# A two-block transformer on one Trainium2 core: MLP up units in pairs by seven half-token products

### What does this kernel compute?

```python
D_FF_2 = 4 * D_MODEL                      # 4096
def rmsnorm_2(x, g):
    y = xf * lax.rsqrt(jnp.mean(xf * xf, axis=-1, keepdims=True) + EPS)
    return (y * g).astype(x.dtype)

def sqrelu_mlp(x, w_up, w_down):          # 1024 x 4096, 4096 x 1024
    return jnp.square(jax.nn.relu(x @ w_up)) @ w_down

# layer 0: recurrent block, then the MLP; then the shared keys and values
# layer 1: attention, then the MLP
h = h + sqrelu_mlp(rmsnorm_2(h, mlp_norm[l]), w_up[l], w_down[l])
```

### Which lines change?

The up weights are still multiplied with the same input, and the down weights with the same hidden values, but both are cut differently.

**Pairs.** The first four up units of each MLP stay as they were. The other 28 are taken in 14 pairs. For a pair, the 1024 input features are cut into two halves of four tiles, the 512 tokens into two halves of 256, and the two units are the two halves of the output. That is a product of two 2 x 2 block matrices. It is computed by seven block products instead of eight (Winograd's form of Strassen's scheme): four sums of weight blocks (S1 to S4, made anew for each pair) are multiplied by token blocks or sums of token blocks (T, made once per MLP), and the results are added up in PSUM and on VectorE. One block product (`half_product`) is 4 x 3 matmuls of 256 columns.

**Down halves.** The hidden features are taken in eight stages of four tiles instead of four quarters of eight. A down unit now holds the weights of two output tiles for four hidden tiles, so `X` gets twice as many additions, each after 4 x 3 matmuls. In a window, four such half units of the stage behind run between the seven block products of a pair. The last stage's eight halves stand at the end.

**Other engines.** VectorE makes the weight sums and the token sums and adds up the block products. ScalarE makes high parts of the sums, copies block products from PSUM and squares. GpSimd makes the low parts of the sums and of two of the four token blocks. The first token sums are made during the last units ahead of the MLP. Some details (addresses, semaphores, helper functions that give slices) are left out here.

```diff
 # TensorE
+            def half_product(bank, wh, wl, xh, xl, fresh=True):
+                for k in range(4):
+                    c = slice(k * P, (k + 1) * P)
+                    m = three(ps[:, bank, 0:HS], wh[:, c], wl[:, c], xh(k), xl(k), fresh and k == 0, k == 3, not fresh)
+                return m
...
+                def window(i, w):
+                    u, q = pair_unit(U0, i, w), pair_at(n, i, w)
...
+                    pe.wait_ge(w_lo_half, u + 1)
+                    if later:
+                        pe.wait_ge(st_c, q * 2)
+                    half_product(BANK_Q, *slot_part(c + 1, 1), *half_of_h(4, 0))
+                    pe.wait_ge(w_lo_half, u + 2)
+                    half_product(BANK_G, *slot_part(c, 1), *tokens(3)).then_inc(w_used, 1)
+                    pe.wait_ge(w_lo_ready, u + 1)
+                    if later:
+                        pe.wait_ge(st_lin, q * 2)
+                    half_product(BANK_R, *slot_part(c + 1, 0), *half_of_h(0, 0)).then_inc(w_used, 1)
+                    pe.wait_ge(w_lo_ready, u + 2)
+                    half_product(BANK_V, *sum_part(w, S1_), *tokens(0)).then_inc(st_mm, 1)
+                    pe.wait_ge(w_lo_half, u + 3)
+                    pe.wait_ge(unit_out, u)
+                    if w % 2 == 0:
+                        pe.wait_ge(lo_ready, i * 8 + (SPLIT[f"mlp{n}"] + 4 + 2 * w))
+                    down(c + 2, 0, 0, y0).then_inc(d_mm, 1)
+                    pe.wait_ge(st_lo, q * 3 + 1)
+                    pe.wait_ge(st_copy, q * 4 + 2)
+                    half_product(BANK_R, *sum_part(w, S2_), *tokens(1), fresh=False).then_inc(st_mm, 1)
...
+                for j in range(4):
+                    unit(U0 + j, U0 + j, ps[:, (U0 + j) % 4, :], Hh, Hl, 8, U0 + j - 3, None if j else SPLIT[f"mlp_in{n}"])
+                    if j == 0:
+                        norm(f"mlp{n}")
+                pe.wait_ge(t_lo_v, 2 * (n + 1))
+                pe.wait_ge(t_lo_g, 2 * (n + 1))
+                for w in range(4):
+                    window(0, w)
...
 # ScalarE, start of the MLP
+                relu(0)
+                act.wait_ge(t_sum, n + 1)
+                for t in (3, 0, 1, 2):
+                    nc.scalar.activation(T_hi[:, t, :, :], T_raw[:, t, :, :], ACT.Copy).then_inc(t_hi, 1)
+                tick(U0 + 1)
+                up_hi(0)
+                relu(1)
+                hi_second(0, 0)
+                hi_unit(0, 0, 1)
+                hi_sum(0, 0, S1_)
+                hi_sum(0, 0, S2_)
+                hi_sum(0, 0, S4_, 2)
+                up_hi(1)
...
 # GpSimd
+            def low_pair(n, U0, i, w):
...
+                eng.wait_ge(w_hi_ready, u + 2)
+                eng.wait_ge(st_sum, q * 4 + 3)
+                nc.gpsimd.tensor_tensor(w_lo[:, s1, S:UNIT], w_raw[:, s1, S:UNIT], f(w_hi[:, s1, S:UNIT]), ALU.subtract).then_inc(w_lo_half, 1)
+                eng.wait_ge(st_sum, q * 4 + 4)
+                nc.gpsimd.tensor_tensor(w_lo[:, s2, S:UNIT], w_raw[:, s2, S:UNIT], f(w_hi[:, s2, S:UNIT]), ALU.subtract).then_inc(w_lo_half, 1)
+                nc.gpsimd.tensor_tensor(w_lo[:, s1, 0:S], w_raw[:, s1, 0:S], f(w_hi[:, s1, 0:S]), ALU.subtract).then_inc(w_lo_ready, 1)
+                for m, o in enumerate((S1_, S2_, S4_, S3_)):
+                    if m < 3:
+                        eng.wait_ge(st_hi, q * 3 + (m + 1))
+                    nc.gpsimd.tensor_tensor(sums_of(E_lo, w, o), sums_of(E_raw, w, o), f(E_hi[:, w % 2, o:o + 1, :]),
+                                            ALU.subtract).then_inc(st_lo if m else w_lo_ready, 1)
...
+                def window(i, w):
+                    low_pair(n, U0, i, w)
+                    if isinstance(i, int) and i == 0 and w == 0:
+                        low_tokens(2)
+                    for j in (2, 3):
+                        low(pair_unit(U0, i, w, j), (U0 + j) % WSLOTS)
+                low_tokens(1)
+                for w in range(4):
+                    window(0, w)
...
 # VectorE
+            def token_sums(n, k):
...
+                link(VE.scalar_tensor_tensor(T_raw[:, 0, k, :], X[:, k, HS:S], g1, T_raw[:, 0, k, :], ALU.mult, ALU.subtract))
+                VE.scalar_tensor_tensor(T_raw[:, 2, k, :], late, g2, T_raw[:, 2, k, :], ALU.mult, ALU.subtract)
+                link(VE.scalar_tensor_tensor(T_raw[:, 1, k, :], late, g2, T_raw[:, 0, k, :], ALU.mult, ALU.subtract))
+                i = VE.scalar_tensor_tensor(T_raw[:, 3, k, :], early_, g2, T_raw[:, 1, k, :], ALU.mult, ALU.subtract)
+                if k == 3:
+                    i.then_inc(t_sum, 1)
...
                 link(root(f"mlp{n}", RS[:]))
+                token_sums(n, 2)
+                token_sums(n, 3)
+                up(0)
+                low_tokens(3, 1)
+                for o in (S1_, S2_, S4_, S3_):
+                    weight_sum(0, 0, o)
+                low_tokens(0, 2)
+                up(1)
+                up(2)
+                up(3)
+                for w in range(4):
+                    window(0, w)
...
+                def window(i, w):
+                    c11(i, w)
...
+                        weight_sum(i, w + 1, S1_)
+                        weight_sum(i, w + 1, S2_)
+                        down(i, w, 0)
+                        weight_sum(i, w + 1, S4_)
+                        weight_sum(i, w + 1, S3_)
...
+                    c12(i, w)
+                    linear(i, w, 0)
+                    down(i, w, 1)
+                    low(i, w, 0)
+                    c2(i, w)
+                    linear(i, w, 1)
...
+                    down(i, w, 2)
+                    low(i, w, 1)
+                    down(i, w, 3)
```

More of the change, by code:

```diff
@@ L21 @@
 UNIT = 8 * P
+HS = S // 2
+S1_, S2_, S4_, S3_ = range(4)
+COPY_G, COPY_R1, COPY_V, COPY_R2 = range(4)
+BANK_Q, BANK_G, BANK_V, BANK_R = 4, 5, 6, 7
 WSLOTS = 4
@@ L401, in _ @@
                 at = u0 + 4
-            lows(at, UO)
+            lows(at, UM0 + 4)
+            low_mlp(0, UM0)
+            lows(UK, UO)
             low(UO, 0)
@@ L420, in _ @@
                     low(UO + 2 + (h > 4), 2 + (h > 4))
-            with eng.Fori(UO // WSLOTS + 1, NU // WSLOTS) as i:
-                for s in range(WSLOTS):
-                    low(i * WSLOTS + s, s)
+            lows(UO + 4, UM1 + 4)
+            low_mlp(1, UM1)
         @block.scalar
@@ L811, in mlp @@
                 norm_root(f"mlp{n}", D)
[L813 to L817, removed]
-                        act.wait_ge(w_used, u + 1)
[L819 to L826, removed]
@@ new lines, in up_hi, with window @@
+                def up_hi(j):
+                    act.wait_ge(src_ready, SRC[f"mlp{n}"] + j + 1)
+                    nc.scalar.activation(Y_hi[:, j, :], XS[:, j % 2, :], ACT.Copy).then_inc(hi_ready, 1)
+                def window(i, w, last=False):
+                    hi_unit(i, w, 3)
+                    copied(i, w, COPY_G)
+                    copied(i, w, COPY_R1)
+                    copied(i, w, COPY_V)
+                    if last:
+                        hi_unit(i, w, 4)
+                        hi_unit(i, w, 5)
+                    else:
+                        hi_second(i, w + 1)
+                        hi_unit(i, w, 5)
+                        hi_sum(i, w + 1, S1_)
+                        hi_sum(i, w + 1, S2_)
+                    copied(i, w, COPY_R2)
+                    if not last:
+                        hi_sum(i, w + 1, S4_, 2)
+                    squared(i, w, 0)
+                    hi_unit(i, w, 6)
+                    squared(i, w, 1)
@@ new lines, in mlp @@
+                hi_unit(0, 0, 2)
+                up_hi(2)
+                relu(3)
+                up_hi(3)
+                for w in range(4):
+                    window(0, w)
+                with act.Fori(1, QUARTERS - 1) as i:
+                    for w in range(4):
+                        window(i, w)
+                window(QUARTERS - 1, 0)
+                window(QUARTERS - 1, 1, True)
+                split_weights(U0 + 63, U0 + 63)
+                if n == 0:
+                    for k in range(7):
+                        x_tile("kv_norm", "mlp0")(k)
+                        if k in (1, 3):
+                            tick(U0 + 62 + k // 2)
@@ new lines, in mlp @@
+                link(root(f"mlp{n}", RS[:]))
+                token_sums(n, 2)
[8 more added lines that the diff above has]
+                up(3)
+                for w in range(4):
+                    window(0, w)
+                with dve.Fori(1, QUARTERS - 1) as i:
+                    for w in range(4):
+                        window(i, w)
```

282 lines of the change are left out of this document (225 added, 57 removed).

### Where does the old version spend its time?

The page is one execution under the profiler, slowest core; times in us unless marked ns, Lnnn a source line. Parts: engine busy times, 40 slices in busy tenths (PEclk is TensorE's granted clock), DMA queues, the critical chain, the costliest instruction groups (busy, mean ns, idle before and its releaser), DMA issues.

```text
span 2750.4 us, 34272 instructions
## 1 busy us (share of the span) xinstructions
PE 2708.3 (98%) x12398; PEld 2203.9 (80%) x12398; DVE 1215.4 (44%) x1603; ACT 1061.8 (39%) x1566; POOL 1323.3 (48%) x1028
## 2 busy tenths in 40 slices
PE   9999999999999999999999999999999998999999
PEld 7777787888877788787888877788888876788887
DVE  6755555222258645555121268633324237343222
ACT  4444434222343444434222348423324338433222
POOL 5455445544465545455444465454444432354443
PEclk9999999999999999999999999999999999999999
DMA  4233322233233333322323322223223220223233
GB/s 144 93 102 97 99 92 85 95 97 100 93 100 100 98 95 99 100 92 85 100 93 99 100 92 92 92 92 100 92 98 122 85 77 16 69 92 100 93 98 99
DMA packets 72699, 259.16 MB, mean 94 GB/s; under 512 B 8192, under 2 KB 9088, under 8 KB 72448
## 3 DMA queue, kind: packets, MB, share of 16 engines
q1 hardware_dynamic: 71280, 254.17, 29.0%
q10 hardware_dynamic: 1296, 3.28, 0.3%
HBM read 255.31 MB, written 2.10 MB: 94 GB/s over the span
## 4 chain that ended last, share of the span: by engine, by line
PE 67%; issue 13%; POOL 10%; DVE 5%; ACT 2%; DMA 1%; POOLq 0%; DVEq 0%; SPq 0%
PE ps L902 20%; PE ps L904 20%; PE ps L903 20%; POOL w_lo L370 6%; POOL w_lo L368 5%; PE ps L1170 1%; DVE XS L1981 1%; ACT w_hi L433 1%; DMA w_raw<-w_all 1%; DVE fb L1980 1%; PE ps L1065 1%; DVE st L1545 1%; PE ps L936 1%; PE ps L930 1%; PE ps L931 1%
## 5 line engine op out<-in xcount | busy, mean ns | idle before, releaser
L368 POOL TENSOR_TENSOR w_lo<-w_raw,w_hi 128x512 fp32r<-128x512 f32 x476 | 634.4, 1333 | 1327.1 <-ACT w_hi L433 1326.3
L902 PE MATMUL ps<-H_hi,w_hi 128*128 128x512 f32 x2160 | 858.4, 397 | 9.9 <-POOL w_lo L370 5.7
L904 PE MATMUL ps<-H_hi,w_lo 128*128 128x512 f32 x2160 | 841.4, 390 | 0.0
L903 PE MATMUL ps<-H_lo,w_hi 128*128 128x512 f32 x2160 | 841.0, 389 | 0.0
L433 ACT ACTIVATE w_hi<-w_raw 128x1024 fp32r<-128x1024 f32 x476 | 499.6, 1055 | 552.1 <-DMA w_raw<-w_all 551.8
L370 POOL TENSOR_TENSOR w_lo<-w_raw,w_hi 128x512 fp32r<-128x512 f32 x476 | 654.6, 1375 | 0.0
L902 PEld LDWEIGHTS ps<-H_hi,w_hi 128*128 128x128 f32 x2160 | 405.5, 188 | 109.8 <-issue 14.4
L903 PEld LDWEIGHTS ps<-H_lo,w_hi 128*128 128x128 f32 x2160 | 405.6, 188 | 89.2 <-issue 7.4
L904 PEld LDWEIGHTS ps<-H_hi,w_lo 128*128 128x128 f32 x2160 | 405.4, 188 | 85.3
L902 PE MATMUL ps<-Y_hi,w_hi 128*128 128x512 f32 x1168 | 457.8, 392 | 7.4 <-DVE Y_lo L1693 2.8
L904 PE MATMUL ps<-Y_hi,w_lo 128*128 128x512 f32 x1168 | 455.2, 390 | 0.0
(11 more groups left out here) (284 smaller groups left out, 2589.9 us busy)
## 6 DMA issues: line engine op xcount, KB each, us to landing
w_raw<-w_all SPq DMA_DIRECT2D x476, 512.0 KB, 3.5
X<-xT SPq DMA_DIRECT2D x8, 256.0 KB, 5.5
rel_bias<-bias ACTq DMA_DIRECT2D x1, 2048.0 KB, 8.9
outT<-X SPq DMA_DIRECT2D x8, 256.0 KB, 3.0
sguw<-sgu_wT ACTq DMA_DIRECT2D x2, 256.0 KB, 3.2
CS<-cossin SPq DMA_DIRECT2D x1, 256.0 KB, 7.7
sgub<-sgu_b ACTq DMA_DIRECT2D x2, 128.0 KB, 3.1
sgug<-sgu_g ACTq DMA_DIRECT2D x2, 128.0 KB, 3.2
```

Of the source, the lines that this page charges most:

```text
L368: nc.gpsimd.tensor_tensor(w_lo[:, s, 0:UNIT // 2], w_raw[:, s, 0:UNIT // 2], f(w_hi[:, s, 0:UNIT // 2]), ALU.subtract).then_inc(w_lo_half, 1)
L902: MM(out, wh, xh, start=start, stop=False)
L903: MM(out, wh, xl, start=False, stop=False)
L904: return MM(out, wl, xh, start=False, stop=stop)
```

### How fast was the old version?

| | |
|---|---|
| median of 3 runs | 2753.43 us (2751.52 to 2753.47) |
| the profiled execution | 2752.11 us |
| its span, first to last instruction | 2750.4 us |
| granted TensorE clock, mean | 0.998 |
| busy: TensorE, VectorE, ScalarE, GpSimd | 98%, 44%, 39%, 48% |

### Did it help?

Slower: a run takes 0.95% more time than it did.

The changed kernel takes 2780.31 us (median of 4 runs, 2778.73 to 2781.15) against 2753.45 for the kernel before in the same comparison: ratio 1.0095, 95% interval 1.0083 to 1.0107. That is 26.9 us more. The prediction was 2777, 23.4 more. The profiled execution took 2781.15, 29.0 more than that of before.

The account below looks back on a forecast made before the run. TensorE, busy 98% of the span, was taken to bound the kernel. Pairs -22.8, starts +42.2 and tail +4 sum to +23.4 us: 2775.5 on the profiled execution, 2777 as median; own range 2764 to 2790, whole range 2743 to 2800.

Parts of the forecast that it names:

- The spacing c: Time between starts of 256-column products on TensorE: taken at 0.120 us, gaining 22.8 us over 28 pairs; break-even 0.130.
- B: Rival: the 13.5 ns beside the columns shrink with them, spacing 0.1135, gain 38.2 us, total 2761; chance 0.20.
- D: Rival: the 13.5 ns vanish and every weight load hides, spacing 0.107, gain 53.5 us, total 2746; chance 0.04.
- E: Rival: weight loads of the half products are not hidden, spacing 0.19, total 2941; chance 0.04.
- F: Rival: steady windows starve, each pair 1 to 2 us late, 28 to 56 us on top, 2805 to 2833; chance 0.10.
- The start: First units of each MLP: TensorE waits before unit 3 and before the first pair; 21.1 us lost per MLP, 42.2 for two.
- the removed stop: TensorE's stop of 1.05 us before the first down unit, 1.2 with its slow first product, was to go.
- The price per meeting of 0.45: At the MLP's start, each of 16 VectorE operations meeting GpSimd adds 0.45 us: 7.2 us in all.
- Rival C: VectorE and GpSimd hardly meet at the start; 29.6 us lost with the tail, 2745 at spacing 0.1135; chance 0.12.
- quiet 13.8: GpSimd's own work from unit 3's lows to the last token remainder, without meetings: 2.5 + 7 x 1.25 + 2.5 us.
- Token work ahead: Token sums in the units before the MLPs (a_out, b_out): nothing, at most 1 us, covered by VectorE's waiting.
- The tail: End of layer 0's MLP: first key unit waits for VectorE's last tile, 2 to 6 us, 4 taken, once.

### Why was the prediction right?

- *The spacing c*: taken at 0.120 with a fixed 13.5 ns per product. It is 0.120, and the fixed part is shown. A window: 21.0 worked out, 21.02 measured, no stops from the second on; rivals B, D, E and F fall. The pairs gain 28 x 0.77 = 21.6 (22.8 forecast).
- *The start*: gap before unit 3 forecast 5.4, measured 5.39 from start to start, 5.2 over the usual spacing; first pair near 1811, measured 1810.84, though its MLP also starts 0.6 later. Per MLP 21.1 forecast, measured 20.3 + 1.5 - 0.7 = 21.1 in layer 0 (the 0.7 is the removed stop, less small gaps, as the rest of the stretch's 10.3) and 20.1 + 2.1 - 0.9 = 21.3 in layer 1. The price per meeting of 0.45, from two rows, held for the four E_lo (1.68 less 1.24). The sum of sixteen such meetings did not (next point). Rival C, that the engines hardly meet, falls by the E_lo at 1.68.
- *Luck in the start*: GpSimd idles 2.21 us for a weight sum that VectorE made late (1791.31, 2.85 us). The forecast had such waiting in its upper bound alone. From unit 3's lows to the last token remainder GpSimd takes 20.4 us (1790.3 to 1810.7) where the forecast had 21, so its work with all meetings is 18.2. Less the forecast's quiet 13.8 that leaves about 4.5 for the meetings, not 7.2. The wait fills the place: errors of 2.2 and 2.7 nearly cancel.
- *Token work ahead*: 0 to 1 forecast, +0.6 measured. Between the MLPs +0.5. Neither is shown to be an effect: with the same token work the first MLP starts anywhere from 1766.09 to 1771.02 in the traces of the other runs, and the stretch between the MLPs is 269.05 in several, less than the 269.13 of before.
- *The tail was the mis-sized term*: 4 forecast (2 to 6), 7.1 measured. VectorE's pace was near the forecast: seven steps from 2109.70 to 2134.09, 3.5 us each, within 3.0 to 4.4. The gaps are 0.7 + 0.8 + 2.1 = 3.6, close to the 4. But the forecast's sum does not give its range: eight tiles at 3.0 to 4.4 less 21.8 are 2 to 13, and 6.2 at the pace measured. The gaps are less, since the key units work on the first tiles while VectorE makes the last. What the term left out is the clock: after the last gap twelve products go 0.427 apart (the 1.2 GHz level) instead of 0.227, 2.4 us, and the small products around them take 0.8 more. The start's sum had such a term, the tail's had none. In the trace with unit 3's split first these 3.2 us are missing and the tail is 3.5, so how far the term was off also depends on the execution. VectorE's first and last addition:

```profile
2109.70 0.69 DVE L2342 TENSOR_TENSOR X<-X,ps 128x512 f32<-128x512 f32 x1 [2.23 <-PE ps L1075]
...
2134.09 0.69 DVE L2342 TENSOR_TENSOR X<-X,ps 128x512 f32<-128x512 f32 x1
```

In sum: -21.6 + 42.4 + 7.1 + 1.1 = 29.0, of the profiled executions.

### What carries over to other kernels?

A scheme that saves a little in each of many regular steps (0.77 us in 28) has to be judged at its edges: two starts and one tail took 49.5 us, and nothing in the steady windows shows them. In a fixed order, follow the first step's operands through every engine to find what queues ahead of them; moving one wait only moves the stop to the next operand, and of the edits tried only the one that reorders all engines together removed it. A stop of TensorE of about 2 us or more was mostly followed by slow products, 1.3 to 3.2 us on top. But behind the same stop of 1.9 at the tail it was from nothing to 3.2, so a difference of this size between two runs needs a look at the spacing before it is put down to an edit.

### What did the hardware show?

- A float32r product costs 53.5 ns per 128 columns and 13.5 ns fixed (512, 384, 256 columns: 227, 173.5, 120), down to 111 at 128 columns, the spacing of the weight loads in the earlier trace rows. At the 1.2 GHz level the fixed part is not seen: 427 and 213 ns for 512 and 256 columns, in the stretches with a granted clock of 0.51. So half-width products lose nothing at the lower level and 6% at the higher one.
- VectorE and GpSimd took turns, they did not share. GpSimd's token remainder (1790.26 to 1793.61) overlaps VectorE's two: it ends 2.23 us after the first of them has ended (1791.38), about its quiet 2.36, and VectorE's weight sum ends 0.55 after GpSimd's end (1794.16), less than its quiet 0.69. The Trainium skill says so ("SBUF — State Buffer", section "SBUF: two separate sides"): the port pair of the two engines is held for a whole instruction, and a VectorE operation takes part where it has two SBUF inputs. The trace agrees on both counts: with one input in PSUM, VectorE stayed at 0.69 and GpSimd at 1.24 in the run with the ups reading PSUM. So a meeting has no fixed price: it depends on which of the two comes second and on what the first has left to do. The weight sum lost 2.16 us beside a token remainder of 2.36, an E_lo 0.44 beside operations of 0.69.
